# Four plain one-hot rows in one VectorE instruction, GpSimd's rows dropped, ScalarE on a gated row

**Profile.** How to read it: one execution, slowest core, us unless ns; L and a number is a source line. 1 busy time by engine, 2 the same in 40 slices (tenths; PEclk the granted TensorE clock), 3 DMA queues, 4 the chain that set the end, 5 groups by cost and what they waited for, 6 DMA issues and landing times. The chain is left out here.

```text
span 3167.9 us, 42380 instructions
## 1 busy us (share of the span) xinstructions
PE 2985.1 (94%) x14292; PEld 2422.8 (76%) x14292; DVE 2139.6 (68%) x4227; ACT 1282.2 (40%) x1960; POOL 526.8 (17%) x664
## 2 busy tenths in 40 slices
PE   7999999988988889999999999999998899989997
PEld 5678876877777777788888888888877677856886
DVE  5574435346788958888888888888883682545333
ACT  4443343223355642344444444444444332455222
POOL 1023450003477740000000000000001030034000
PEclk8999999999999999999999999999999999989998
DMA  2220002322233354444333334443332212200331
GB/s 105 74 67 28 21 24 94 107 93 98 83 140 140 137 213 135 133 133 132 128 121 124 123 126 132 132 126 124 124 130 80 74 41 67 93 1 12 122 95 72
DMA packets 138195, 317.01 MB, mean 100 GB/s; under 512 B 9296, under 2 KB 74960, under 8 KB 135888
## 3 DMA queue, kind: packets, MB, share of 16 engines
q1 hardware_dynamic: 135440, 281.38, 27.5%
q10 hardware_dynamic: 2624, 33.93, 2.6%
HBM read 275.43 MB, written 39.85 MB: 100 GB/s over the span
## 5 line engine op out<-in xcount | busy, mean ns | idle before, releaser
L197 DVE TENSOR_TENSOR split<-raw,split 128x1024 fp32r<-128x1024 f32 x172 | 209.7, 1226 | 435.0 <-ACT split L188 434.6
L188 ACT ACTIVATE split<-raw 128x1024 fp32r<-128x1024 f32 x220 | 231.5, 1058 | 637.6 <-PE merge L214 193.0
L2172 PE MATMUL up<-up_high,weight_high 128*128 128x512 f32 x700 | 272.3, 389 | 0.0
L2173 PE MATMUL up<-up_low,weight_high 128*128 128x512 f32 x700 | 272.3, 389 | 0.0
L2174 PE MATMUL up<-up_high,weight_low 128*128 128x512 f32 x700 | 272.3, 389 | 0.0
L365 POOL TENSOR_TENSOR xl<-col,xh 128x512 fp32r<-128x512 f32 x8 | 10.0, 1271 | 1073.1 <-ACT xh L337 1073.1
L1867 POOL TENSOR_SCALAR hot<-count,second 128x128 f32<-128x128 f32 x256 | 172.7, 689 | 36.8 <-PE score L1748 25.7
L1748 PEld LDWEIGHTS score<-hot,hot 128*128 128x128 f32 x1024 | 135.1, 200 | 54.9 <-POOL hot L1867 31.2
L1748 PE MATMUL score<-hot,hot 128*128 128x128 f32 x1024 | 142.9, 288 | 34.3 <-POOL hot L1867 19.1
L1918 DVE TENSOR_SCALAR hot<-count,first,gate 128x128 f32<-128x128 f32 x512 | 172.9, 401 | 0.0
L2301 PE MATMUL dt<-xh,split 128*128 128x512 f32 x416 | 162.0, 390 | 1.8 <-ACTq L2419 1.8
(11 more groups left out here) (510 smaller groups left out, 7859.9 us busy)
## 6 DMA issues: line engine op xcount, KB each, us to landing
raw<-in_stream SPq DMA_DIRECT2D x440, 512.0 KB, 3.6
gates<-stage ACTq DMA_DIRECT2D x16, 2048.0 KB, 6.7
gate<-gates SPq DMA_DIRECT2D x32, 1024.0 KB, 8.0
h<-in_x SPq DMA_DIRECT2D x4, 512.0 KB, 6.1
h<-in_x SPq DMA_DIRECT2D x1, 2048.0 KB, 8.5
h_saved<-h SPq DMA_DIRECT2D x1, 2048.0 KB, 7.5
h<-h_saved SPq DMA_DIRECT2D x1, 2048.0 KB, 14.2
rows<-h SPq DMA_DIRECT2D x4, 512.0 KB, 2.6
```

Of the source, the lines that this page charges most:

```text
L188: act.activation(g.high[t % slots], g.raw[:, t % RAW, :], ACT.Copy).then_inc(g.high_split, 1)
L197: dve.tensor_tensor(g.low[t % slots], g.raw[:, t % RAW, :], g.high[t % slots], ALU.subtract).then_inc(g.low_split, 1)
L2172: pe.matmul(bank, wh, uh, start=start, stop=False, skip_group_check=True)
L2173: pe.matmul(bank, wh, ul, start=False, stop=False, skip_group_check=True)
```

**Starting point.**

- three runs: 3176.21, 3178.32, 3180.08 us (median 3178.32)
- profiled execution: 3169.57 us, its span (first to last instruction) 3167.9 us
- mean granted TensorE clock: 0.973
- busy share of the span: PE 94%, PEld 76%, DVE 68%, ACT 40%, POOL 17%
- quads of the four tiles: from about 871 to 1139 us
- after the last quad: three fillers, the barrier, `peer_early`

**Reference program.**

```python
q = (x @ w_query).astype(f32).reshape(b, s, PEER_HEADS, 2, PEER_HALF)
s1 = jnp.einsum("bshc,hkc->bshk", q[..., 0, :], keys_1.astype(f32))
s2 = jnp.einsum("bshc,hkc->bshk", q[..., 1, :], keys_2.astype(f32))
v1, i1 = lax.top_k(s1, PEER_TOPK)
v2, i2 = lax.top_k(s2, PEER_TOPK)
cand_score = (v1[..., :, None] + v2[..., None, :]).reshape(b, s, PEER_HEADS, PEER_TOPK * PEER_TOPK)
...
```

**Patch.** Of a quad's eight rows, VectorE now makes the four plain ones with one `tensor_tensor` of 512 elements per partition, both inputs broadcast (stride 0), and three gated ones; ScalarE makes the fourth gated one, as gate - gate * |first - count| cut at 0, for which it negates the tile's gates once (`negate`, a 128 x 128 activation at the start of a tile); GpSimd makes none and keeps only the splits. `SPREAD` goes from (4, 4, 3, 2) to (4, 3, 2, 2), so 5 fillers instead of 3 follow the last quad. The load of the first gates goes from SyncE's queue to ScalarE's, behind the second of these five.

```diff
-SPREAD = (4, 4, 3, 2)
+SPREAD = (4, 3, 2, 2)
...
                 stream_load_each(g, sp, N_QUERY + EARLY)
-                for s in range(2):
-                    sp.wait_ge(stored[s], 16 * S // GROUP // 2)
-
-                sp.dma_start(g.gate[:, :, :, :], g.gates[:, :, 0:4, :].rearrange("n p e t -> p n e t"))\
-                  .then_inc(g.first_gates, 16)
+                sp.wait_ge(stored[1], 16 * S // GROUP // 2)
                 sp.dma_start(g.h[:, :, :], saved).then_inc(g.rows_back, 16)
...
-                    pe.wait_ge(third_made, n + 1)
+                    pe.wait_ge(last_made, n + 1)
...
+                def negate(t):
+
+                    act.activation(less[:, :], gate[:, t * P:t * P + P], ACT.Copy, scale=-1.0).then_inc(negated, 1)
+
                 def distance(n):
 
                     t = n * QUAD + QUAD - 1
-                    act.activation(hot2[:, n % 4, QUAD - 1, :], count[:, :], ACT.Abs, scale=-1.0,
-                                   bias=second[:, t:t + 1]).then_inc(apart, 1)
+                    act.activation(hot1[:, n % 4, QUAD - 1, :], count[:, :], ACT.Abs, scale=-1.0,
+                                   bias=first[:, t:t + 1]).then_inc(apart, 1)
 
                 def last_row(n):
+                    act.wait_ge(negated, n // PER_TILE + 1)
                     act.wait_ge(apart, n + 1)
-                    hot = hot2[:, n % 4, QUAD - 1, :]
-                    act.activation(hot, hot, ACT.Relu, scale=-1.0, bias=1.0).then_inc(third_made, 1)
+                    t = n * QUAD + QUAD - 1
+                    hot = hot1[:, n % 4, QUAD - 1, :]
+                    act.activation(hot, hot, ACT.Relu, scale=less[:, t % P:t % P + 1],
+                                   bias=gate[:, t:t + 1]).then_inc(last_made, 1)
...
                 for j in range(n_spread, EARLY):
                     down_done(j)
+                    if j == n_spread + 1:
+                        for s in range(2):
+                            act.wait_ge(stored[s], 16 * S // GROUP // 2)
+
+                        act.dma_start(g.gate[:, :, :, :], g.gates[:, :, 0:4, :].rearrange("n p e t -> p n e t"))\
+                           .then_inc(g.first_gates, 16)
...
-                def rows(n):
-                    if n >= 4:
-                        pool.wait_ge(product, n - 3)
-                    pool.sem_inc(pool_passed, 1)
-                    for k in range(BY_POOL):
-                        at = n * QUAD + k
-                        ins = pool.tensor_scalar(hot2[:, n % 4, k, :], count[:, :], second[:, at:at + 1], None,
-                                                 ALU.is_equal)
-                    ins.then_inc(second_made, 1)
...
-                    for k in range(QUAD):
+                    at = slice(n * QUAD, n * QUAD + QUAD)
+                    dve.tensor_tensor(hot2[:, n % 4, :, :], count[:, :].unsqueeze(1).to_broadcast([P, QUAD, N_KEYS]),
+                                      second[:, at].unsqueeze(2).to_broadcast([P, QUAD, N_KEYS]),
+                                      ALU.is_equal).then_inc(second_made, 1)
+                    for k in range(QUAD - 1):
                         at = n * QUAD + k
                         ins = dve.tensor_scalar(hot1[:, n % 4, k, :], count[:, :], first[:, at:at + 1],
                                                 gate[:, at:at + 1], ALU.is_equal, ALU.mult)
-                    for k in range(BY_POOL, QUAD - 1):
-                        at = n * QUAD + k
-                        ins = dve.tensor_scalar(hot2[:, n % 4, k, :], count[:, :], second[:, at:at + 1], None,
-                                                ALU.is_equal)
                     ins.then_inc(first_made, 1)
```

More of the change, by code:

```diff
@@ L1653, in peer_route @@
     eight = g.at("eight", R + 52.75, [P, hk])
+    less = g.at("less", R + 56.5, [P, P])
     chosen = g.at("chosen", R + 48, [P, TOPK, 2 * hk], F32R)
@@ L1658, in peer_route @@
     saved = nc.dram_tensor("h_saved", [S, D], F32, kind="Internal").ap().rearrange("(t p) d -> p t d", p=P)
-    FIRST, BY_POOL = 3, 2
+    FIRST = 3
     per_half, per_pick, steps_of = 5 * TT, 5 * HEADS, 13
@@ L1663, in peer_route @@
     (passed, pool_passed, act_passed, q_read, scored, s_read, key_picked, key_kept, counted, summed, picked, step, grown,
-     chosen_made, turned, kept, activated, second_made, first_made, third_made, apart, product, read, h_saved) = (
+     chosen_made, turned, kept, activated, second_made, first_made, last_made, apart, negated, product, read, h_saved) = (
         g.sem(x) for x in (
@@ L1667, in peer_route @@
             "counted", "summed", "picked", "pick_step", "exp_done", "chosen", "turned", "kept", "activated", "second_hot",
-            "first_hot", "second_hot_by_act", "apart", "product", "read", "h_saved"))
+            "first_hot", "first_hot_by_act", "apart", "negated",
+            "product", "read", "h_saved"))
     stored = [g.sem(f"stored{s}") for s in range(2)]
@@ L1814, in _ @@
                         act.wait_ge(product, t * PER_TILE)
+                        act.wait_ge(last_made, t * PER_TILE)
+                    negate(t)
                     for q in range(4):
@@ L1859, in low @@
                     split_low(g, pool, 0, N_QUERY + j + 2)
-                def rows(n):
-                    if n >= 4:
-                        pool.wait_ge(product, n - 3)
-                    pool.sem_inc(pool_passed, 1)
-                    for k in range(BY_POOL):
-                        at = n * QUAD + k
-                        ins = pool.tensor_scalar(hot2[:, n % 4, k, :], count[:, :], second[:, at:at + 1], None,
-                                                 ALU.is_equal)
-                    ins.then_inc(second_made, 1)
                 for j in range(FIRST_DOWN):
                     low(j)
[L1873 to L1888, removed]
+                for j in range(FIRST_DOWN, EARLY):
                     low(j)
```

**Effect.** About level: a run takes 0.27% more time than it did.

The changed kernel takes 3184.59 us (median of 20 runs, 3175.17 to 3192.84); the kernel before, over 20 runs, 3176.03 (3167.69 to 3182.52). The ratio is 1.0027, with a 95% interval from 1.0019 to 1.0035: slower by 8.6 us, between 6.0 and 11.1.

What follows compares the result with a forecast made beforehand. VectorE was taken to set the pace of all four tiles. Tiles +1.9, -2.5, -1.7 and +2.9 sum to +0.6; with the tail's +10.9, +11.5 us on 3178.32 gives 3189.8, forecast 3184 to 3197 (56%), range 3168 to 3200.

Steps and rivals of the forecast that it cites:

- The bound: Tiles 0 to 3: VectorE, which never waits, sets the pace up to its last row, not GpSimd.
- VectorE's quad, 1.38: VectorE's rows: 0.61 us for the new compare plus 0.77 for three gated rows, against 1.31 inside `pick`.
- Tile 3's +2.9: Tile 3, no `pick` left: 32 quads at 1.38 instead of 1.29 us, +2.9 us.
- the +1.9 us of each of the other tiles: Tiles 0 to 2, inside `pick`: 27 quads at +0.07 us make each tile 1.9 us longer.
- the 0.07: VectorE's quad inside `pick`: 1.38 us after against the mixed 1.31 before, +0.07 per quad.
- Fillers, +10.9 behind, -4.1 and -3.9 in the tiles: 16 chunks behind the last quad +10.9 us; tiles 1 and 2: stalls -2.05 each, ends -2.4 and -1.5.
- The gate load, 0: First gates' load moved to ScalarE's queue: its reader never waited and no new wait arises, 0 us.
- ScalarE, covered: ScalarE's second activation: +0.1 to +0.2 us per quad, `negate` 0.3 per tile, under its 87.2 us of waiting.
- Fast compare: Rival, new compare: runs at the cast's rate, 0.34 us, quad 1.11, total 3164, faster; 7%.
- Splits no longer stalling: Rival, GpSimd's ten remaining splits: stop stalling VectorE, 20 us less, 3169, faster; 7%.
- Ends give back more: Rival, ends of tiles 1 and 2: each returns most of a filler, 3178 to 3184, no change; 20%.
- A starved TensorE: Rival, inside `pick`: TensorE idles and its clock falls, or compare collides with splits; 9 us added, 3199 and above; 10%.

Runs made afterwards that it cites:

- mixed rows: Changed kernel with SPREAD (4, 4, 3, 2), GpSimd keeping two plain rows, VectorE making two plain by one compare and three gated: 3162.69 us, ratio 0.9966.
- splits by VectorE: Kernel before, with the low splits of the fillers woven into the quads made by VectorE instead of GpSimd: 3160.07 us, ratio 0.9948.
- the fillers alone moved: Kernel before with SPREAD (4, 3, 2, 2) and nothing else: 3183.40 us, ratio 1.0018.
- the fillers back: Changed kernel with SPREAD (4, 4, 3, 2) again, rows and gate load as changed: 3179.76 us, ratio 1.0005.
- the gates by SyncE: Changed kernel with the first gates loaded from SyncE's queue again, as before the change: 3186.25 us, ratio 1.0033.

**Why the prediction was right.**

**The bound.** It rested on one reading, VectorE busy 65.97 of 66.20 us, set against a wait table that named GpSimd. Confirmed from both sides: GpSimd's rows taken off, TensorE stands idle longer before its products; VectorE's time per quad or per split cut (mixed rows, splits by VectorE), the stretch shrinks by 8.2 and 14.5 us, where those cuts were expected to give 8 and 11.

**VectorE's quad, 1.38.** Measured 1.37, from a compare of 0.60 (taken: 0.61). Tile 3's +2.9 is right: VectorE's rows there take 46.4 us instead of 43.4. What was mis-sized is the +1.9 us of each of the other tiles: tile 0 came out as -0.1. Taken apart by VectorE's timeline, up to the start of `total` (the first instruction behind the last row inside `pick`) and from there to the next `keep`:

| tile 0 | before | after | measured | forecast |
|---|---|---|---|---|
| 27 groups of rows | 43.64 | 44.93 | +1.3 | +1.9 |
| rest of `pick` | 16.72 | 16.31 | -0.4 | 0 |
| end of the tile | 15.13 | 14.19 | -0.9 | 0 |

The rows gave less because the four groups beside a split cost the same before and after, 13.5 us together; the forecast had charged the 0.07 on them too. The rest of `pick` also got shorter beside an idle GpSimd, which the prediction had counted for the rows alone. And the end of the tile starts with TensorE behind a pause of 2.9 us, in both kernels, but not at the same rate:

```profile
931.56 2.04 PE L1748 MATMUL score<-hot,hot 128*128 128x128 f32 x8 [2.90 <-issue]
```

```profile
936.78 1.13 PE L1746 MATMUL score<-hot,hot 128*128 128x128 f32 x8 [2.92 <-issue]
```

The first is the kernel before, with a granted clock of 0.50 from 931.5 to 934.6 us, the lower of the two levels (1.2 GHz); the second the changed one, with 1.00 from 936.8 on. It is no single case: over the first 3.2 to 3.9 us of the ends of tiles 0 to 2 the granted clock is 0.55, 0.53 and 0.64 in the kernel before and 0.56, 0.61 and 0.88 with the fillers alone moved, but 1.00, 0.86 and 1.00 in the changed kernel and 1.00, 1.00 and 0.93 with the fillers back. It goes with the new rows; why, no run shows.

For all rows together the forecast was 3 x 1.9 + 2.9 = 8.6, and the fillers-back run shows 4.4, about half: +4.2 up to `total` in the three tiles instead of +5.7, -2.5 at their ends instead of nothing, and +2.8 in tile 3.

**Fillers, +10.9 behind, -4.1 and -3.9 in the tiles.** 2.9 net; the run alone shows 5.4. Behind the last product it is 10.9, as forecast. Tiles 1 and 2 give back 6.4 in that run instead of 8.0, and the quads of tile 3 take 1.0 more instead of nothing. Near the start of tile 3 (6 to 12 us behind `keep`) the granted clock is 0.80 there and 1.00 before, which may be where that comes from; I have no run that controls it.

**How much of it was luck.** The mechanism held, but the sum is better than its parts: 11.5 forecast against 10.6 in the stretch and 8.6 by the medians, because rows 4.2 too dear and fillers 2.5 too cheap lie on opposite sides. And 3184.59 is inside the forecast of 3184 to 3197 by only 0.6 us. It lies 5.2 below the 3189.8 forecast: 2.9 are the sum, and 2.3 the time it was added to, the median of three runs, 3178.32, where that of twenty is 3176.03.

**The gate load, 0.** Shown by the stretch of the run with the gates by SyncE.

**ScalarE, covered.** Its second activation grew by 0.18 us, at the upper end of the 0.1 to 0.2 taken, and of its cover of 87.2 us 57.1 are left.

**The rivals.** Fast compare: no, 0.60. Splits no longer stalling: no, 2.90 us groups in the trace. Ends give back more: tiles 1 and 2 gave no more than forecast, though every end had the quicker start told above. A starved TensorE: only in part; the granted clock of tile 3 is 0.93 against 0.96, and VectorE waits for a product there for 0.3 us, once.

**What to carry to other kernels.**

Before taking work from the engine that the waits name, find the one that never waits: the last of several makers to arrive is often one that was held by the consumer. Filler work belongs where another engine sets the pace, as much of it as the consumer has slack, and not behind the end. Fewer instructions on the pacing engine are no gain in themselves: here one compare for four rows replaced two short ones, and cost more; for two rows, with GpSimd's rows kept, it paid.

**What the runs showed of the hardware that I had not expected.**

An engine that is the bound can gain by taking over an instruction: a 128x1024 subtraction holds VectorE's rows for 2.05 us when GpSimd makes it and costs 1.12 us when VectorE makes it. The Trainium skill (SBUF — State Buffer, "Who interferes with whom") has the exclusive lock on a shared pair of ports, with which the stall agrees; that the way out is to move the work onto the engine that suffers, the runs showed.

GpSimd's rows beside VectorE's do not always cost VectorE the same. In the run with the splits by VectorE, six quads in a row of tile 0 (889.90 to 899.33) take 1.21 or 1.22 us each with GpSimd at work beside them, as if VectorE were alone. In the kernel before, most took 1.33 to 1.36, and only single ones 1.20 or 1.21. Over all of tile 0's 27 groups the difference is small, 1.29 us against 1.31 for those without a stall. In the six, GpSimd's own rows are the longer ones (two in 1.37 us below, where in the kernel before fourteen took 8.24 behind a split, 0.59 each). Who pays seems to depend on how the two fall into step; I have no run that controls it.

```profile
889.52 1.37 POOL L1867 TENSOR_SCALAR hot<-count,second 128x128 f32<-128x128 f32 x2 [0.20 <-PE score L1748]
...
889.90 1.11 DVE L1930 TENSOR_SCALAR hot<-count,first,gate 128x128 f32<-128x128 f32 x4
...
891.11 0.08 DVE L1964 MATCH_VALUE_LOAD work<-best,cand 128x8 f32 x1
```
